# RWKV-7 scan in chunks: the chunk inverse applied to two factors ahead of the scan

## The chip, the cores and the metric

One core of a Trainium2 chip runs the whole kernel in float32. The metric is the device time of one execution in microseconds (us). The engines are TensorE (PE, its weight loads shown as PEld), VectorE (DVE), ScalarE (ACT), GpSimd (POOL) and SyncE (SP, which issues most transfers).

## The reference

The kernel computes one layer of a hybrid network for 512 latent and 128 context tokens of width 2048: modulation, one input projection, a bidirectional RWKV-7 branch, a bidirectional HGRN2 branch, gates, an output projection, a mixture of 16 experts, and a final norm. The change is in the RWKV-7 branch alone: 16 heads of size 64, in two directions. Each is this recurrence over the tokens:

```python
def step(s, inp):
    r_t, w_t, k_t, v_t, kk_t, a_t = inp
    sa = einsum('bhvk,bhk->bhv', s, -kk_t)
    s = (s * w_t[:, :, None, :] + sa[..., None] * (kk_t * a_t)[:, :, None, :]
         + v_t[..., None] * k_t[:, :, None, :])
    return s, einsum('bhvk,bhk->bhv', s, r_t)
```

## The kernel before, in words

The stage `stage_rwkv` takes the heads in pairs: eight rounds (`PAIRS`), one head in the upper 64 partitions and one in the lower. The 640 tokens are ten chunks of 64 (`NCH`, `L`). With the decays folded into its factors, a chunk needs products within itself and, as each token's update depends on those before it, the inverse of a triangular 64 x 64 matrix. A round has these parts, and every engine runs them in the order in which they are written out, with semaphores between them:

- *First products* (`lora`, `sums`, values turned), then a block of projection products, then `grams`: in three groups of chunks (4, 4 and 2) and for both directions, Bc with [KR0, KR1] ("g1"), Kc with [KR0, KR1] ("g2"), KR0 with Bc ("g3"), and Bc and Kc turned into BK. VectorE multiplies each result by a triangular mask on its way to SBUF (into X, AR and X), and ScalarE copies BK. KR has two halves: KR0 comes from the key direction kk, KR1 from r.
- *Inverse* (`inverse`): products of 32 x 32 tiles in five levels, the off-diagonal quarter from "far" and "corner" products. GpSimd places the diagonal quarters (L517, L519), VectorE the corner (L923). The result is in `X[d][:, c, 0, :]`.
- *Scan* (`scan`): ten steps, both directions beside each other, with direction 1 running through the chunks backwards. A step is a chain: KR0 times the state plus Ak times the values (`scan_part(..., 1)`), which ScalarE copies with its sign changed to `nR` (L817); the inverse times `nR`, which VectorE copies to `cSA` (L935); BK times `cSA`, from which VectorE makes the next state `Sc` (L943, or L940 where no state goes on) with `Ec`, the decayed old state (L949). Beside the chain stand `from_values` (what the values alone give) and `causal` with the `Rb` products, which make the outputs in PSUM banks 6 and 7 and half of a third pair.
- *End of the round*: outputs to `ysum`, norm, gate, `round_done`. The next round's first products wait for it.

`heads` (L558) issues one product for both heads of a pair, each in its own 64 x 64 quarter of the array; with `cross=1` it takes the two other quarters. Direction 0 is straight and direction 1 is crossed in most places. A product in float32 is two matmul rows in the profile, so a call of `heads` is four rows.

The input projection of the *next* round and of the gates is spread through all of this: `fill(n)` (L544) issues the next n of 224 products per round (128 x 128 weights, 320 columns), wherever the queue would wait. Seven tiles of 32 products make a round; a tile's two PSUM banks alternate between 0/1 and 2/3, and ScalarE empties them (`take_raw`, `take_gate`). The last round has only 128 of these products, as there is no next round; they run out inside its inverse. In the first seven rounds the order is 8, 8, 76 before the grams, 80 within the inverse, 5 and 5 around "far", 4 before the scan, 10, 8 and 20 after it.

The names of rows: `out<-in` lists what a product reads, moving operand first. So `psR<-Sc,KR` is KR0 times the state, `psR<-nR,X` the inverse times nR, `psR<-cSA,BK` the state's update, `psR<-Vn,AR` and `psR<-Vn,BK` are `from_values`, `psR<-AR,Vn` and `psR<-KR,Sc` `causal`, `psR<-X,cSA` the output's product with Rb. AR holds Ak and Rk.

Of the kernel before, what the change touches and what calls it, by code (L numbers as in the profile page):

```python
# [286 lines left out]
def make_masks(nc, pool, s_m, C):  # L287
# [17 lines left out]
    for d in range(2):  # L305
        link(nc.gpsimd.memset(cm[:, 3 * d, :], -1.0))
# [99 lines left out]
def stage_rwkv(nc, I, O, S):  # L406


    with ExitStack() as ctx:
# [19 lines left out]
        Bc, Kc = ([sb(f"{n}{d}", [P, NCH, L]) for d in both] for n in ("Bc", "Kc"))  # L429
        AR = [sb(f"AR{d}", [P, NCH, 2, L]) for d in both]  # L430
        X = [sb(f"X{d}", [P, NCH, 4, L]) for d in both]
        Ak, Rk = ([AR[d][:, :, i, :] for d in both] for i in range(2))
# [3 lines left out]
        Ec, nR, cSA = ([sb(f"{n}{d}", [P, L]) for d in both] for n in ("Ec", "nR", "cSA"))  # L436
# [31 lines left out]
        late_bank = lambda r: 2 * (r % 2)  # L468
        inv_copied = lambda r, q: r * INV + q + 1
# [62 lines left out]
        def _(pe):  # L532
# [28 lines left out]
            def grams(r):  # L561
                for g, (c0, n) in enumerate(GROUPS):
                    u = 2 * (3 * r + g)
                    factor = lambda d, c: KR[d][:, c].rearrange("p g l -> p (g l)")
                    cs = range(c0, c0 + n)
                    if u:
                        W("g3_taken", u)
                    for c in cs:
                        for d in both:
                            mm = heads(cols(4 + d, n, P)[:, c - c0, :], Bc[d][:, c, :], factor(d, c), cross=d)  # L570
                            if c == cs[-1]:
                                mm.then_inc(sem("g1"), 1)
                    if u:
                        W("bk_taken", u)
                    for c in cs:
                        for d in both:
                            mm = heads(cols(6 + d, n, P)[:, c - c0, :], Kc[d][:, c, :], factor(d, c))
                            if c == cs[-1]:
                                mm.then_inc(sem("g2"), 1)
                    W("m_ready", u + 2)  # L580
# [18 lines left out]
            def inverse(r):  # L599
# [4 lines left out]
                W("bk_taken", last)  # L604
                W("tt_begun", 4 * last)
# [41 lines left out]
                fill(5)  # L647
                W("far_taken", UNITS * (r + 1))
                for c in range(NCH):
# [3 lines left out]
            def scan(r):  # L653
                W("tt_placed", 12 * (r + 1))
                W("corner_placed", 4 * (r + 1))
                W("s0_in", 32 * (r + 1))
                W("tile_taken", min(first_gate(r) + 5, TILES))
                W("v_crossed", 2 * (r + 1))

                def sums_of(d, j):  # L660
                    c = order[d][j]
                    return ps[:, 6 + d, c * L:(c + 1) * L] if c < 8 else ps[:, late_bank(r) + d, HALF + (c - 8) * L:HALF + (c - 7) * L]

                def from_values(j):
                    for d in (1, 0):
                        heads(scan_part(r, d, j, 1), Ak[d][:, order[d][j], :], Vn[0][:, order[d][j], :], stop=j == 8, part=True, cross=d)
                    for d in (1, 0):
                        mm = heads(scan_part(r, d, j, 0), BK[d][:, order[d][j], 1, :], Vn[d][:, order[d][j], :], start=False, stop=False, part=True, cross=d)
                        if j == 8:
                            mm.then_inc(sem(f"r_sums{d}"), 1)  # L670

                def causal(d, j):
                    c = order[d][j]
                    heads(sums_of(d, j), Vn[0][:, c, :], Rk[d][:, c, :], start=j == 0, stop=False, part=True)
                    if j != 8:
                        heads(sums_of(d, j), Sc[d][:, j % 2, :], KR[d][:, c, 1, :], start=False, stop=False, part=True)
                for d in both:
                    heads(scan_part(r, d, 1, 0), s0[:, d, :], ci).then_inc(sem("s0_turned"), 1)
                from_values(0)
                for j in range(NCH):  # L680
                    q = j % 2
                    hs = j != 8
                    for d in both:
                        W(f"state_ready{d}", 11 * r + j + 1)
                        if hs:
                            heads(scan_part(r, d, j, 1), KR[d][:, order[d][j], 0, :], Sc[d][:, q, :], start=False, part=True, cross=d)\
                                .then_inc(sem(f"r_sums{d}"), 1)
                    causal(0, j)
                    for d in both:
                        W(f"nr_ready{d}", 10 * r + j + 1)  # L690
                        heads(scan_part(r, d, j, 2), X[d][:, order[d][j], 0, :], nR[d], start=False, part=True).then_inc(sem(f"sa_sums{d}"), 1)
                        if d == 0:
                            causal(1, j)
                    if j + 1 < NCH:
                        from_values(j + 1)
                    for d in both:
                        W(f"sa_ready{d}", 10 * r + j + 1)
                        heads(scan_part(r, d, j, 0), BK[d][:, order[d][j], 0, :], cSA[d], start=False, part=True, cross=d)\
                            .then_inc(sem(f"state_sums{d}"), 1)
                    for d in both:  # L700
                        heads(sums_of(d, j), cSA[d], Rb[d][:, order[d][j], :], start=False, part=True, cross=d).then_inc(sem("y_sums"), 1)
# [3 lines left out]
                W("y_added", 2 * r + 1)  # L705

            fill(3 * TILE)
            for r in range(PAIRS):
# [21 lines left out]
                fill(76)  # L730
# [11 lines left out]
                W("y_added", 2 * r + 2)  # L742
# [1434 lines left out]
```

## Time and profile before

| | |
|---|---|
| time, median of 3 runs | 4464.65 us (4464.39 to 4466.87) |
| the profiled execution's own time | 4468.22 us |
| its span in the trace | 4466.5 us |
| TensorE busy | 4142.5 us (93%) |
| VectorE, ScalarE, GpSimd busy | 1336.9, 476.5, 239.3 us |
| rounds of `stage_rwkv` | the last instruction of VectorE in a round (L977) starts at 426.2 us in the first and 1754.6 us in the eighth |

The span is what the trace covers, and the time of the run lies a little over it. Two matmuls in flight count once in the busy time, and a product's flight after its issue counts too, so a TensorE that waits for the result of its own last product is shown as busy.

### The profile page before, as it was taken

How to read it: one execution, taken by the hardware profiler on the slowest of the kernel's cores; microseconds unless marked ns; L12 is line 12 of the kernel's file. 1: busy time of each engine (PE TensorE's matmuls, PEld its weight loads, DVE VectorE, ACT ScalarE, POOL GpSimd, SP SyncE). 2: the span in 40 equal slices, each digit the busy share in tenths (PEclk: the TensorE clock that was granted, in tenths of full speed). 3: DMA queues.
4: the chain of work that ended last, by engine and by line, in shares of the span. 5: the costliest groups of instructions: out<-in, count | busy, mean ns of one | idle time of the engine just before them, and what ended most of it. 6: DMA issues, size and time to landing. Idle time of an engine off the chain costs nothing. (4 is left out here: it accounts for less than half of the span.)

```text
span 4466.5 us, 99115 instructions
## 1 busy us (share of the span) xinstructions
PE 4142.5 (93%) x46257; PEld 2446.3 (55%) x46257; DVE 1336.9 (30%) x2787; ACT 476.5 (11%) x920; POOL 239.3 (5%) x522
## 2 busy tenths in 40 slices
PE   5999999999999996999999879999959999999995
PEld 2667677676767765777777645544433333333331
DVE  1133352534425242244444531111130111112112
ACT  1012121212112121001111000000010000000001
POOL 0010101101010111000000000000000000000000
PEclk7999999999999997999999989999979999999997
DMA  9211111212111122212222048861159999999996
GB/s 357 65 55 47 55 57 39 59 39 66 44 54 49 40 61 61 67 50 60 55 56 61 22 163 277 274 234 61 66 228 358 381 385 401 391 387 400 385 393 268
DMA packets 414702, 733.87 MB, mean 164 GB/s; under 512 B 16270, under 2 KB 259284, under 8 KB 391380
## 3 DMA queue, kind: packets, MB, share of 16 engines
q1 hardware_dynamic: 405364, 686.12, 42.7%
q0 software_dynamic: 8928, 41.43, 3.3%
q8 instruction: 363, 5.95, 0.5%
q14 instruction: 47, 0.39, 0.0%
HBM read 686.59 MB, written 40.89 MB: 163 GB/s over the span
## 5 line engine op out<-in xcount | busy, mean ns | idle before, releaser
L544 PE MATMUL psR<-hT,slot 128*128 128x320 f32 x3584 | 1021.6, 439 | 9.3 <-PEq L346 6.2
L544 PEld LDWEIGHTS psR<-hT,slot 128*128 128x128 f32 x3584 | 666.2, 190 | 282.4 <-issue 18.3
L1123 PE MATMUL psH<-hT,slot 128*128 128x320 f32 x1536 | 427.4, 436 | 18.7 <-PEq L55 18.7
L1123 PEld LDWEIGHTS psH<-hT,slot 128*128 128x128 f32 x1536 | 288.5, 190 | 135.1 <-issue 20.1
L1123 PE MATMUL psH<-hT,whg 128*128 128x320 f32 x1024 | 283.4, 433 | 0.0
L1414 PE MATMUL psM<-branches,slot 128*128 128x512 f32 x512 | 265.5, 600 | 8.2 <-PEq L55 8.2
L1123 PEld LDWEIGHTS psH<-hT,whg 128*128 128x128 f32 x1024 | 192.4, 190 | 77.1
L2008 DVE SCALAR_TENSOR_TENSOR slot<-slot,psE 128x512 f32<-128x512 f32 (+1 forms) x32 | 16.3, 551 | 587.4 <-ACT slot L1968 587.4
L596 PEld LDWEIGHTS psR<-X 32*32 32x32 f32 x12160 | 131.9, 107 | 90.4 <-issue 89.7
L918 DVE TENSOR_TENSOR X<-X,psR 128x160 f32<-128x160 f32 x128 | 41.1, 321 | 458.4 <-ACT X L807 388.0
L596 PE MATMUL psR<-X 32*32 32x32 f32 (+1 forms) x12160 | 153.7, 200 | 22.8 <-issue 14.5
L1415 PEld LDWEIGHTS psM<-branches,slot 128*128 128x128 f32 x512 | 98.0, 191 | 123.8 <-issue 123.8
L1593 PE MATMUL psO<-slot,mergedT 128*128 128x512 f32 x360 | 158.3, 602 | 6.1 <-DMA slot<-in_w_out 5.6
L1887 PE MATMUL psE<-hT,xg 128*32 128x512 f32 x1280 | 153.6, 598 | 4.8 <-DMA hT<-in_moe_w_gate 2.8
L1887 PE MATMUL psE<-branches,xg 128*32 128x512 f32 x1280 | 153.6, 598 | 3.0 <-DMA branches<-in_moe_w_up 3.0
L1887 PE MATMUL psE<-mergedT,xg 128*32 128x512 f32 x1280 | 154.9, 602 | 0.8 <-DMA mergedT<-in_moe_w_gate 0.8
L1593 PEld LDWEIGHTS psO<-slot,mergedT 128*128 128x128 f32 x360 | 69.2, 193 | 95.1 <-issue 88.6
L1998 DVE TENSOR_TENSOR xg<-psE,A 128x384 f32<-128x384 f32 (+1 forms) x96 | 31.8, 373 | 273.4 <-PE psE L1872 273.4
L1462 DVE SCALAR_TENSOR_TENSOR slot<-gth,psM 128x512 f32<-128x512 f32 x32 | 22.0, 688 | 288.1 <-PE psM L1415 288.1
L1415 PE MATMUL psM<-branches,slot 128*128 128x128 f32 x512 | 98.8, 275 | 0.0
L1671 DVE TENSOR_TENSOR prod<-psO,g1b 128x512 f32<-128x512 f32 x20 | 13.7, 687 | 259.0 <-PE psO L1593 198.0
L1414 PEld LDWEIGHTS psM<-branches,slot 128*128 128x128 f32 x512 | 78.8, 193 | 19.1 <-issue 19.1
(375 smaller groups left out, 4863.8 us busy)
## 6 DMA issues: line engine op xcount, KB each, us to landing
slot<-in_w_in SPq DMA_DIRECT2D x83, 1024.0 KB, 5.8
hT<-in_ada_w SPq DMA_DIRECT2D x64, 1024.0 KB, 8.4
hT<-in_moe_w_gate SPq DMA_DIRECT2D x48, 1024.0 KB, 20.1
branches<-in_moe_w_up SPq DMA_DIRECT2D x48, 1024.0 KB, 19.1
mergedT<-in_moe_w_gate SPq DMA_DIRECT2D x45, 1024.0 KB, 21.3
mergedT<-in_moe_w_down SPq DMA_DIRECT2D x40, 1024.0 KB, 20.1
hT<-in_moe_w_down SPq DMA_DIRECT2D x40, 1024.0 KB, 21.9
branches<-in_moe_w_down SPq DMA_DIRECT2D x40, 1024.0 KB, 23.1
```

The source lines that it names most:

```text
L544: mm = nc.tensor.matmul(ps[:, 2 * (n % 2) + h, 0:HALF], w[n % SLOTS][:, k, :], S["hT"][:, k, h * HALF:(h + 1) * HALF], start=(k == 0), sto ...
L596: mm = nc.tensor.matmul(out[quarter[i]], lhsT(i), rhs(i), start=True, stop=True)
L918: V.tensor_tensor(X[d][:, c0:c0 + n, 2, 0:BL], X[d][:, c0:c0 + n, 2, 0:BL], cols(4 + q % 4, n, 3 * BL)[:, :, L:3 * BL], ALU.add).then_inc( ...
L1123: mm = nc.tensor.matmul(ps[:, b + h, 0:HALF], w[i][:, k, :], S["hT"][:, k, h * HALF:(h + 1) * HALF], start=(k == 0), stop=(k == KT - 1))
L1414: nc.tensor.matmul(SAMPLE(j, g), lhsT, br[:, g, k, 0:NS], start=(k == 0), stop=(k == PAIRS - 1))
L1415: mm = nc.tensor.matmul(PROMPT(j, g), lhsT, br[:, g, k, NS:T], start=(k == 0), stop=(k == PAIRS - 1))
L1462: nc.vector.scalar_tensor_tensor(out=m[:, 0:NS], in0=th[s][:, g, 0:NS], scalar=1.0, in1=SAMPLE(j, g), op0=ALU.add, op1=ALU.mult).then_inc( ...
L1593: mm = nc.tensor.matmul(ps[:, bank(n, t), :], mT[:, k, t * P:(t + 1) * P], w[i % RING][:, k % 2, :], start=(k == 0), stop=(k == KT - 1))
L1671: V.tensor_tensor(prod[u % 2][:, :], ps[:, bank(n, t), :], g1b[:, s, cut], ALU.mult).then_inc(s_p, 1)
L1887: mm = nc.tensor.matmul(ps[MS * c + 32 * t:MS * c + 32 * t + 32, g, :], xg[e % 2][:, kt, 32 * t:32 * t + 32], w[:, kk * FF + c * 512:kk * ...
L1998: V.tensor_tensor(x[:, :, cut], o[:, :, cut], bcast(A2[:, k0:k0 + n, s], w, 2), ALU.mult).then_inc(s_xm, 1)
L2008: V.scalar_tensor_tensor(out=h[:, :], in0=h[:, :], scalar=1.0, in1=ps[:, b, at:at + n], op0=ALU.add, op1=ALU.mult)\
```

## The change

- KR0 times the state and Ak times the values both went through the inverse in each step. Now a part `through_inverse` multiplies the inverse with KR0 and with Ak for all chunks, ahead of the scan, giving `WZ` (in the place of Bc and Kc). The first product of a step then gives cSA at once: WZ0 times the state plus WZ1 times the values. `nR` is gone.
- For this KR0 is turned (`kr_turned`, copied by ScalarE with the sign changed to KT_, which lies over the buffers t4 and t5), and Ak is made in turned form (AT) by a wider g3, KR0 with [Bc, Kc]; g2 computes Rk only. The causal mask for it has the other sign.
- In the scan VectorE copies cSA of direction 0, ScalarE that of direction 1 (two buffers in turn), and ScalarE makes Ec (`decay`). The initial state is turned within the inverse.
- The outputs' product with Rb of direction 1 (`crossed`) goes to a free part of the scan's own banks, one step later; all other outputs add up in banks 6 and 7. One ScalarE copy and two VectorE additions of 320 columns collect them.
- Eight projection products move from the block before the grams (76 to 68) into them and behind them (2, 2, 1 and 3). The one less before "corner" and the two less behind the scan make the three before `through_inverse`.

```diff
@@ cmask
-        link(nc.gpsimd.memset(cm[:, 3 * d, :], -1.0))
+        link(nc.gpsimd.memset(cm[:, 3 * d:3 * d + 2, :], -1.0))
@@ buffers
-        AR = [sb(f"AR{d}", [P, NCH, 2, L]) for d in both]
-        X = [sb(f"X{d}", [P, NCH, 4, L]) for d in both]
+        BC = WZ = [sb(f"BC{d}", [P, NCH, 2, L]) for d in both]
+        Bc, Kc = ([BC[d][:, :, i, :] for d in both] for i in range(2))
+        Rk = [sb(f"Rk{d}", [P, NCH, L]) for d in both]
+        KT_ = [chunks(t[:, :]) for t in (t4, t5)]
+        X = [sb(f"X{d}", [P, NCH, 5, L]) for d in both]
+        AT = [X[d][:, :, 4, :] for d in both]
+        SETS = [GROUPS, (GROUPS[1], GROUPS[0], GROUPS[2])]
+        set_bank = lambda r, d, g: (4, 2 * (1 - r % 2), 6)[g] + d
@@ TensorE, grams
-                            mm = heads(cols(6 + d, n, P)[:, c - c0, :], Kc[d][:, c, :], factor(d, c))
+                            mm = heads(cols(6 + d, n, L)[:, c - c0, :], Kc[d][:, c, :], KR[d][:, c, 1, :])
...
+                    if g == 0:
+                        W("tile_taken", first_gate(r) + 2)
+                    else:
+                        W("kr_taken", u)
+                    for c in cs:
+                        for d in both:
+                            mm = heads(cols(late_bank(r) + d, n, L)[:, c - c0, :], KR[d][:, c, 0, :], ci, cross=d)
...
+                    fill(2 if g < 2 else 1)
                     W("m_ready", u + 2)
...
-                            mm = heads(cols(4 + d, n, L)[:, c - c0, :], KR[d][:, c, 0, :], Bc[d][:, c, :], cross=d)
+                            mm = heads(cols(4 + d, n, P)[:, c - c0, :], KR[d][:, c, 0, :], wide(BC, d, c), cross=d)
@@ TensorE, inverse
-                fill(5)
+                fill(4)
                 W("far_taken", UNITS * (r + 1))
+                W("s0_in", 32 * (r + 1))
+                for d in both:
+                    heads(ps[:, 7, 256 + d * L:256 + (d + 1) * L], s0[:, d, :], ci).then_inc(sem("s0_turned"), 1)
@@ TensorE
+            def through_inverse(r):
+                W("tt_placed", 12 * (r + 1))
+                W("corner_placed", 4 * (r + 1))
+                for d in both:
+                    W(f"state_ready{d}", 11 * r + 1)
+                W("tile_taken", min(first_gate(r) + 5, TILES))
+                for g in range(3):
+                    for d in both:
+                        c0, n = SETS[d][g]
+                        for c in range(c0, c0 + n):
+                            o = cols(set_bank(r, d, g), n, P)[:, c - c0, :]
+                            heads(o[:, 0:L], KT_[d][:, c, :], X[d][:, c, 0, :], cross=d)
+                            mm = heads(o[:, L:P], AT[d][:, c, :], X[d][:, c, 0, :], cross=d)
+                        mm.then_inc(sem(f"wz_sums{d}"), 1)
@@ TensorE, a step of the scan (after)
+                    for d in both:
+                        W(f"state_ready{d}", 11 * r + j + 1)
+                        if j != 8:
+                            heads(scan_part(r, d, j, 2), WZ[d][:, order[d][j], 0, :], Sc[d][:, j % 2, :], start=False, part=True, cross=d)\
+                                .then_inc(sem(f"sa_sums{d}"), 1)
+                    if j:
+                        crossed(j - 1)
+                    for d in both:
+                        causal(d, j)
+                    for d in both:
+                        W(f"sa_ready{d}", 10 * r + j + 1)
+                        heads(scan_part(r, d, j, 0), BK[d][:, order[d][j], 0, :], at_step(cSA, d, j), start=False, part=True, cross=d)\
+                            .then_inc(sem(f"state_sums{d}"), 1)
+                    heads(sums_of(order[0][j]), cSA[0], Rb[0][:, order[0][j], :], start=False, part=True).then_inc(sem("y_sums"), 1)
+                    if j + 1 < NCH:
+                        from_values(j + 1)
@@ TensorE, the round
-                fill(76)
+                fill(68)
...
                 grams(r)
+                fill(3)
                 inverse(r)
+                fill(3)
+                through_inverse(r)
                 fill(4)
                 scan(r)
-                fill(10)
+                fill(4)
+                W("y_added", 2 * r + 2)
+                fill(4)
@@ ScalarE
+                    for d in both:
+                        W("kr_turned", (3 * r + g) * 2 + d + 1)
+                        A(KT_[d][:, c0:c0 + n, :], cols(late_bank(r) + d, n, L), ACT.Copy, scale=-1.0).then_inc(sem("kr_taken"), 1)
...
+                def decay(d, j):
+                    W(f"state_ready{d}", 11 * r + j + 1)
+                    A(Ec[d][:, :], Sc[d][:, j % 2, :], ACT.Copy, scale=etot[d][:, order[d][j]:order[d][j] + 1]).then_inc(sem(f"decayed{d}"), 1)
...
                 for j in range(NCH):
-                    for d in both:
-                        W(f"r_sums{d}", 10 * r + j + 1)
-                        A(nR[d][:, :], scan_part(r, d, j, 1), ACT.Copy, scale=-1.0).then_inc(sem(f"nr_ready{d}"), 1)
+                    W("sa_sums1", 10 * r + j + 1)
+                    A(cSA[1][:, j % 2, :], scan_part(r, 1, j, 2), ACT.Copy).then_inc(sem("sa_ready1"), 1)
+                    if ends(j):
+                        for d in both:
+                            decay(d, j + 1)
@@ VectorE
-                        V.tensor_tensor(AR[d][:, cs], two(d, 6), bcast(C["cm"][:, 3 * d + 1:3 * d + 3], n, 1), ALU.mult).then_inc(sem("g2_taken"), 1)
+                        V.tensor_tensor(Rk[d][:, cs, :], cols(6 + d, n, L), bcast(C["cm"][:, 3 * d + 2], n, 1), ALU.mult).then_inc(sem("g2_taken"), 1)
...
-                        V.tensor_tensor(X[d][:, cs, 0, :], cols(4 + d, n, L), bcast(C["cm"][:, 3 * (1 - d)], n, 1), ALU.mult).then_inc(sem("g3_taken"), 1)
+                        V.tensor_tensor(X[d][:, cs, 0:5:4, :], two(d, 4),
+                                        bcast(C["cm"][:, 3 * (1 - d):3 * (1 - d) + 2], n, 1), ALU.mult).then_inc(sem("g3_taken"), 1)
...
-                            link(V.tensor_scalar(Ec[d][:, :], Sc[d][:, q, :], etot[d][:, c:c + 1], None, ALU.mult))
```

## Rows read from the trace of the kernel before

**Rows 1.** The page, busy time of each engine over the span.
```profile
PE 4142.5 (93%) x46257; PEld 2446.3 (55%) x46257; DVE 1336.9 (30%) x2787; ACT 476.5 (11%) x920; POOL 239.3 (5%) x522
```
**Rows 2.** Windows: stretch, length, busy us of each engine, granted clock, DMA share, GB/s.
```profile
484.40:499.60 15.20, 11.43 (x401) 10.35 (x400) 8.39 (x18) 2.83 (x6) 9.67 (x24) 1.00 0.01 2
```
**Rows 3.** TensorE's waits in the stage: total us, times, longest.
```profile
PE psR L558 <- DVE AR L904: 14.6, 24, 0.7
```
**Rows 4.** Timeline, TensorE: start, length, instructions, [idle before, releaser].
```profile
308.57 2.42 PE L544 MATMUL psR<-hT,slot 128*128 128x320 f32 x8
310.92 0.89 PE L596 MATMUL psR<-X 32*32 32x32 f32 x80
...
597.08 5.65 PE L544 MATMUL psR<-hT,slot 128*128 128x320 f32 x20
602.57 1.24 PE L552 MATMUL psR<-t,bdmask 128*128 128x320 f32 x4
```
**Rows 5.** Timeline, the turned values (ten calls of `heads`).
```profile
442.02 1.38 PE L558 MATMUL psR<-cident,mix 64*64 64x64 f32 x40
```
**Rows 6.** Timeline of the grams, second and third group of a round.
```profile
493.93 0.34 PE L558 MATMUL psR<-cident,Bc 64*64 64x64 f32 x8 [0.71 <-DVE AR L904]
...
494.91 0.62 PE L558 MATMUL psR<-KR,Bc 64*64 64x128 f32 x16
495.12 1.08 ACT L796 ACTIVATE BK<-psR 128x512 f32<-128x512 f32 x2 [4.38 <-PE psR L558]
...
496.26 0.98 PE L558 MATMUL psR<-KR,Kc 64*64 64x128 f32 x14 [0.73 <-ACT BK L796]
...
499.63 0.88 PE L596 MATMUL psR<-X 32*32 32x32 f32 x80 [0.95 <-ACT BK L796]
```
**Rows 7.** Timeline of the scan, from two steps.
```profile
386.00 0.27 PE L558 MATMUL psR<-Vn,AR 64*64 64x64 f32 x2
...
386.11 0.22 PE L558 MATMUL psR<-nR,X 64*64 64x64 f32 x1
...
387.15 0.55 PE L558 MATMUL psR<-Sc,KR 64*64 64x64 f32 x6
...
387.53 0.50 ACT L817 ACTIVATE nR<-psR 128x64 f32<-128x64 f32 x2 [1.60 <-PE psR L558]
...
387.81 0.33 PE L558 MATMUL psR<-nR,X 64*64 64x64 f32 x4
...
388.26 0.51 DVE L935 COPY cSA<-psR 128x64 f32<-128x64 f32 x2 [0.42 <-PE psR L558]
...
388.56 0.53 PE L558 MATMUL psR<-cSA,BK 64*64 64x64 f32 x6
...
388.92 0.56 DVE L943 SCALAR_TENSOR_TENSOR Sc<-psR,etot,Ec 128x64 f32<-128x64 f32 x2 [0.15 <-PE psR L558]
...
389.25 0.55 PE L558 MATMUL psR<-Sc,KR 64*64 64x64 f32 x6
```
**Rows 8.** Timeline, from the inverse into the scan.
```profile
573.90 0.77 POOL L519 MEMSET X<- 32x320 f32 x2
574.95 0.27 PE L558 MATMUL psR<-cident,s 64*64 64x64 f32 x2
```
**Rows 9.** Timeline, the beginning of the grams of the second round.
```profile
484.45 1.10 PE L558 MATMUL psR<-KR,Bc 64*64 64x128 f32 x32
...
485.59 1.29 DVE L899 TENSOR_TENSOR X<-psR,cmask 128x512 f32<-128x512 f32 x2 [9.31 <-PE psR L558]
```
**Rows 10.** Timeline of the last round's inverse, TensorE, behind the last fill.
```profile
1690.57 1.92 PE L596 MATMUL psR<-X 32*32 32x32 f32 x127 [4.71 <-issue]
...
1701.91 1.42 PE L596 MATMUL psR<-X 32*32 32x32 f32 x81 [1.85 <-issue]
```
**Rows 11.** Windows of the last round; columns as in rows 2.
```profile
1690.00:1704.00 14.00, 7.34 (x482) 6.75 (x490) 2.48 (x8) 1.22 (x4) 0.00 (x0) 0.50 0.03 6
...
1713.00:1725.00 12.00, 11.88 (x336) 10.37 (x336) 7.05 (x30) 2.17 (x10) 0.02 (x1) 0.82 0.01 3
```

More of the change, by code:

```diff
@@ L468, in stage_rwkv @@
         late_bank = lambda r: 2 * (r % 2)
+        SETS = [GROUPS, (GROUPS[1], GROUPS[0], GROUPS[2])]
+        set_bank = lambda r, d, g: (4, 2 * (1 - r % 2), 6)[g] + d
+        ends = lambda j: j != 7 and j != 9
+        decays = lambda r, j: 9 * r + sum(1 for i in range(j) if ends(i)) + 1
         inv_copied = lambda r, q: r * INV + q + 1
@@ L563, in grams @@
                     u = 2 * (3 * r + g)
-                    factor = lambda d, c: KR[d][:, c].rearrange("p g l -> p (g l)")
                     cs = range(c0, c0 + n)
+                    wide = lambda t, d, c: t[d][:, c].rearrange("p g l -> p (g l)")
                     if u:
@@ L569, in grams @@
                         for d in both:
-                            mm = heads(cols(4 + d, n, P)[:, c - c0, :], Bc[d][:, c, :], factor(d, c), cross=d)
+                            mm = heads(cols(4 + d, n, P)[:, c - c0, :], Bc[d][:, c, :], wide(KR, d, c), cross=d)
                             if c == cs[-1]:
@@ L604, in inverse @@
                 W("bk_taken", last)
+                W("kr_taken", last)
                 W("tt_begun", 4 * last)
@@ L669, in from_values @@
                         if j == 8:
-                            mm.then_inc(sem(f"r_sums{d}"), 1)
+                            mm.then_inc(sem(f"sa_sums{d}"), 1)
                 def causal(d, j):
                     c = order[d][j]
-                    heads(sums_of(d, j), Vn[0][:, c, :], Rk[d][:, c, :], start=j == 0, stop=False, part=True)
+                    heads(sums_of(c), Vn[0][:, c, :], Rk[d][:, c, :], start=j in (0, 8) and d == 0, stop=False, part=True)
                     if j != 8:
-                        heads(sums_of(d, j), Sc[d][:, j % 2, :], KR[d][:, c, 1, :], start=False, stop=False, part=True)
@@ L677, in scan, with crossed @@
-                for d in both:
-                    heads(scan_part(r, d, 1, 0), s0[:, d, :], ci).then_inc(sem("s0_turned"), 1)
+                        heads(sums_of(c), Sc[d][:, j % 2, :], KR[d][:, c, 1, :], start=False, stop=False, part=True)
+                def crossed(j):
+                    c = order[1][j]
+                    o = cols(scan_bank(r, 1, j), NCH // 2, L, 3 * L)[:, c // 2, :]
+                    heads(o, cSA[1][:, j % 2, :], Rb[1][:, c, :], start=False, part=True, cross=1).then_inc(sem("y_sums"), 1)
@@ L694, in scan @@
                     if j + 1 < NCH:
                         from_values(j + 1)
[L696 to L701, printed above, removed]
@@ L704, in scan @@
                     heads(ps[:, 4 + d, 0:L], Sc[d][:, 0, :], ci).then_inc(sem("final_turned"), 1)
-                W("y_added", 2 * r + 1)
+                crossed(9)
             fill(3 * TILE)
@@ L919, in _ @@
                                             ALU.add).then_inc(sem("inv_added"), 1)
+                W("s0_turned", 2 * r + 2)
+                for d in both:
+                    V.tensor_copy(Sc[d][:, 0, :], ps[:, 7, 256 + d * L:256 + (d + 1) * L]).then_inc(sem(f"state_ready{d}"), 1)
                 W("corner", r + 1)
```

67 lines of the change are left out of this document (26 added, 41 removed).

## The prediction

> **What bounds the kernel now.** I read the page first: TensorE is busy for 93% of the span, no other engine for more than 30% [rows 1], so only what TensorE issues or waits for counts. The windows of one of the eight rounds of the stage in question (the second) have the granted clock at 1.00, its full level of 2.4 GHz, and TensorE busy for 11.4 of 15.2 us in the grams, its least filled part [rows 2]. So this stage lasts as long as TensorE's queue, which holds two kinds of time: issue of products (the projection fills above all), and stretches in which the queue waits for VectorE, ScalarE or GpSimd with nothing else to issue. The list of TensorE's waits gives the visible ones, in the grams above all: 14.6 us in 24 waits for one mask of VectorE's alone [rows 3]. The scan's are not visible there, because a product in flight counts as busy; there the timeline of a step has to be read.
>
> Two prices first. A fill product is two matmul rows: ten take 5.49 us (597.08 to 602.57), so 0.54 us each [rows 4]. A "head" (both halves of one 64-column product, four rows) costs 0.115 us when it follows others of its kind: ten take 1.38 us, 0.22 of it the flight of the last one [rows 5]. Two heads of the two directions, one straight and one crossed, use different quarters of the array and go together: eight pairs take 0.98 us (493.93 to 494.91), 0.12 a pair [rows 6]. Going from small tiles into a fill and back costs 0.19 us (310.92 - 308.57 = 2.35 for four fills, of which 2.16 is theirs) [rows 4].
>
> **The scan's step.** A step takes 2.10 us (387.15 to 389.25) [rows 7]. For direction 0: KR times state issued 387.15, ScalarE begins its negated copy 387.53, inverse times that 387.81, VectorE copies it 388.26, BK times that 388.56, VectorE makes the new state 388.92, next step 389.25. Three products of 0.36 to 0.45 to the reader, three evictions of 0.22, 0.23 and 0.28, and 0.05 to 0.07 for each hand-over: 2.10.
>
> After, one product and one eviction are gone. From the state's end: 0.05, product to reader 0.38, copy 0.23, hand-over 0.07, product to reader 0.36, state update 0.28 = 1.37 us. That is the floor. But TensorE's queue is in order at its waits: the second direction's state ends 0.28 later, its product issues at 0.33, behind it stand the previous step's crossed output and four causal heads, all straight, 0.115 each, to about 0.84. So BK's product of direction 0 issues at 0.85, not 0.73, and 0.36 + 0.28 later the state is done: 1.49. I take 1.50. The second direction (ScalarE copy to 0.95, product 1.02, VectorE from 1.48) fits in it. ScalarE's two decay copies end about 0.55 after the first state's end, long before they are read; VectorE is down to 0.8 us a step. What was Ec on VectorE (0.25 each) was already off the chain, so it gives nothing. I give all ten steps the same 0.60, the ninth too, which reads no state. **Scan: -6.0 us a round.** The turn of the initial state leaves the scan's opening, and with it one product to its reader: **-0.36**. Behind the scan the first fill waited for VectorE's addition; that now stands behind four fills (2.16 us, against one ScalarE copy and two VectorE additions that I put at 1.6 together from the widths and the 1.08 us of BK's 1024 columns [rows 6]): **-0.3**.
>
> **The product with the inverse.** Forty heads are new. They go direction by direction, so without pairing: 40 x 0.115 = 4.6, and one more change of tile shape 0.19: **+4.8**. If neighbours at the borders of sets pair, or if all paired, it would be 4.3 or 2.3; that is the lower bound. The six evictions (under 0.6 us each at 512 columns, as BK's two take 1.08 [rows 6]) are behind the next set, and the last behind the four fills that follow.
>
> **Before it.** Now nine fills (4.86 us) and the corner products stand before the scan, which opens at 574.95, when GpSimd has just ended its placing (573.90 + 0.77 = 574.67) [rows 8]. After, two of the nine are gone from here (1.08) and two heads come (0.23), so TensorE would be there at 574.1, and has to wait for GpSimd to 574.7, since the new products read the inverse: beside fills that is 1.08 - 0.2 = **+0.86**, a wait that two more fills hid.
>
> **The grams.** From 484.45 to 499.63 is 15.2 us [rows 6, 9]. Heads: Kc's product loses half its columns and the Gram with Bc doubles, but the first was unpaired and the second is paired, so 4.4 -> 2.3 and 1.1 -> 2.3; turning KR adds ten pairs, 1.2. Issue is thus unchanged near 10. What goes are waits: 0.71 in front of the turned products, 0.73 for BK, 0.95 at the end [rows 6], each with its like in the other groups. Walking the new order with the same durations: VectorE's masks take 1.29 (two of 512 columns) [rows 9] or some 0.75 (256), so with two fills before the second Gram its inputs are there. VectorE's third mask is now 512 wide; it ends 0.6 us after the turned products, and the next group's first Gram waits for it, twice; the last group waits 0.3 for BK. The three last fills cover BK's copies and GpSimd's identity. I get 16.9 us with 8 fills, 12.6 without, changes of tile shape included: **-2.6**. The fills come out of the block in front, 76 -> 68. It hides VectorE's factors, and VectorE then idles 9.31 us for TensorE's first Gram [rows 9]; 4.3 us less leaves 5.0, so nothing is uncovered. Bounds: all four waits gone -3.6, or the third mask also late for the inverse -1.5.
>
> **Supply of instructions.** In the last round, where the fills have run out, TensorE stops for "issue" after every 127 matmul rows: three such blocks from 1690.57 to 1701.91 take 3.78 us each, of which 1.92 is work [rows 10]. Each matmul row has a weight-load row, so that is 254 rows in 3.78 us. A step now holds 64 + 64 rows, in the new kernel 56 + 56; 254 rows would be 2.27 steps, 3.40 us. That is faster than this supply; the grams and the new products are just about at it (320 rows in 4.6). What was fetched ahead during fills covers part. Fully covered is 0, not at all 1.75 a round; I take **+0.4**. The Trainium skill, "Runtime: NRT & Kernel Launch", section Instruction fetch mechanics, says that crossing a fetch block costs a tail bump that is mostly hidden. By it this term would be 0 and the time 3 us lower; the stops in the last round do not agree with it for dense small products. By it rivals (a) and (b) below would fall away too.
>
> Sum for a round: -6.0 - 0.36 - 0.3 + 4.8 + 0.86 - 2.6 + 0.4 = -3.2 us. Seven rounds: -22.4. In the last one the clock is at 0.50 from 1690 to 1704 and at 0.82 in the 12 us in which the scan opens, which is 4.3 us more at half speed [rows 11]. The new products meet these (2.1 us more, and 0.65 for an eviction that no fill hides), the scan behind them escapes them (0.8 more saved), and the wider addition at the end shows 0.3; the wait for GpSimd is nothing new there: about -1.9. Together -24 us. Against the profiled execution's own 4468.22 (its span of 4466.5 and 1.7 around it): 4444; against the median of 4464.65, which is 3.6 lower, **4440**.
>
> **Rivals.** (a) Supply binds the scan at the last round's average: a step is 3.78 / 2.27 = 1.67 us. Scan -4.4 instead of -6.0, the new products +0.15 more, no 0.4: -1.85 a round, time 4450. For it: the blocks of [rows 10]; against: fills go before, and 4.71 us passed before the first of those blocks, so supply there was at its worst. (b) It ends slower: the present step of 2.10 us is itself set by supply, 256 rows per 4.2 us. Then a step with 7/8 of the rows is 1.84, the scan gives 2.6, the new products take 5.25 and the grams 1.1 more: 1.6 a round the wrong way, 4477. It decides above about 4.0 us per 254 rows. For it: 4.2 is not far from 3.78, and every step is alike. Against: in the step each product follows its releaser by 0.05 to 0.07, and no "issue" stands there. (c) Straight and crossed heads do not go together in the new order: 14 x 0.115 = 1.61 plus the second state's wait, 1.75 a step; scan -3.5 and, at that pace, no 0.4: -1.1 a round, 4456. Against: a crossed product (Vn with AR) starts at 386.00, ahead of the straight one (nR with X) at 386.11 that stands before it in the program [rows 7]. (d) More than I think: step at the floor of 1.37, all new heads paired, all gram waits gone, no lack of supply: -1.3 - 2.3 - 1.0 - 0.4 = -5.0 a round on top, 4400; a part of that gives 4425.
>
> **Numbers.** Forecast 0.58 (own range 4430 to 4448), (a) 0.14, (b) 0.10, (c) 0.08, (d) 0.10. The range 4420 to 4457 leaves out (b) and the best part of (d). A difference under 0.2% (9 us) can't be told from none. Faster: the forecast, (d), most of (a), a third of (c): 0.83; same 0.07; slower 0.10.
>
> **What would show it.** Scan steps 1.50 us apart; 4.6 us for 160 matmul rows reading the inverse; about 0.9 us of idle before them, released by GpSimd; waits in the grams for VectorE's third mask of about 0.6 twice a round; grams 16.9 us with ten fill rows inside and six behind; no idle before the block of first products. I'm wrong if steps stand near 1.67 or "issue" idle appears inside them, if the new products run at half price, or if VectorE reaches its factors after TensorE.

## The result and the profile after

The changed kernel takes 4439.2 us (median of 4 runs, 4434.8 to 4442.4), beside 4465.8 us of the kernel before on the same chip: ratio 0.994, 95% interval 0.9925 to 0.9956. It is faster by 0.6%, or 26.6 us; forecast were 4440 us and a gain of 24. The profiled execution has a span of 4440.5 us and a time of its own of 4442.4.

First the page, the line that answers to [rows 1]:

```profile
PE 4133.5 (93%) x47537; PEld 2444.1 (55%) x47537; DVE 1293.5 (29%) x2587; ACT 528.5 (12%) x1048; POOL 239.5 (5%) x522
```

TensorE has 1280 matmuls more and is busy 9 us less. Both are small beside 4440, so the page says only that nothing else became the bound. TensorE's waits from 190 to 1760 us, the stretch of the eight rounds (total us, times, longest), answer to [rows 3]:

```profile
PE psR L614 <- issue: 14.9, 10, 4.1
PE psR L566 <- DVE X L956: 7.1, 16, 0.4
PE psR L566 <- POOL X L527: 5.2, 7, 2.8
PE psR L566 <- issue: 4.3, 12, 0.6
...
PE psR L566 <- DVE Sc L992: 3.7, 15, 0.3
```

The 14.6 us of 24 waits for VectorE's mask (AR) are gone, and so are the waits for ScalarE's BK. New are 16 waits of 0.45 us for the wider third mask (L956), seven for GpSimd in front of the products with the inverse (six of 0.4 us and, in the last round, one of 2.8), and 12 stops for "issue" at `heads` (L566), of which the trace before had none.

**The grams** of the second round, TensorE's timeline, against [rows 6, 9]:

```profile
481.33 1.96 PE L566 MATMUL psR<-KR,BC 64*64 64x128 f32 x62
483.08 0.27 PE L566 MATMUL psR<-cident,KR 64*64 64x64 f32 x2
...
483.75 1.34 PE L552 MATMUL psR<-hT,slot 128*128 128x320 f32 x4
485.02 1.10 PE L566 MATMUL psR<-BC,KR 64*64 64x128 f32 x32
485.95 1.11 PE L566 MATMUL psR<-cident,BC 64*64 64x64 f32 x64
487.50 1.96 PE L566 MATMUL psR<-KR,BC 64*64 64x128 f32 x62 [0.45 <-DVE X L956]
...
493.68 1.35 PE L566 MATMUL psR<-KR,BC 64*64 64x128 f32 x30 [0.45 <-DVE X L956]
...
497.04 1.88 PE L552 MATMUL psR<-hT,slot 128*128 128x320 f32 x6
498.86 0.89 PE L614 MATMUL psR<-X 32*32 32x32 f32 x80
```

From 481.33 to 498.86 is 17.53 us, in all eight rounds alike, with eight fills in it (4.3 us at 0.54 each). That leaves 13.2 where it was 15.2.

**From the inverse into the scan**, the same view, against [rows 8]:

```profile
572.89 0.33 PE L566 MATMUL psR<-X,t 64*64 64x64 f32 x4 [0.39 <-POOL X L527]
573.05 0.28 PE L566 MATMUL psR<-X 64*64 64x64 f32 x4
...
573.64 0.29 PE L566 MATMUL psR<-X,t 64*64 64x64 f32 x6
...
573.75 0.22 PE L566 MATMUL psR<-X 64*64 64x64 f32 x1
...
576.62 0.28 PE L566 MATMUL psR<-X 64*64 64x64 f32 x4
576.84 2.42 PE L552 MATMUL psR<-hT,slot 128*128 128x320 f32 x8
579.19 0.34 PE L566 MATMUL psR<-Vn,BC 64*64 64x64 f32 x8
```

The forty products take 3.8 us from the first to the last. Most rows hold one head of four matmuls at 0.115 us; where a set of one direction ends and one of the other begins, straight and crossed heads run together.

**The scan**, VectorE's timeline of the same round, against [rows 7]. L983 is the copy of direction 0 to `cSA`, L992 makes the two new states:

```profile
580.48 0.47 DVE L992 SCALAR_TENSOR_TENSOR Sc<-psR,etot,Ec 128x64 f32<-128x64 f32 x2 [0.43 <-PE psR L566]
...
581.88 0.47 DVE L992 SCALAR_TENSOR_TENSOR Sc<-psR,etot,Ec 128x64 f32<-128x64 f32 x2 [0.47 <-PE psR L566]
582.60 0.23 DVE L983 COPY cSA<-psR 128x64 f32<-128x64 f32 x1 [0.24 <-PE psR L566]
583.29 0.48 DVE L992 SCALAR_TENSOR_TENSOR Sc<-psR,etot,Ec 128x64 f32<-128x64 f32 x2 [0.47 <-PE psR L566]
...
586.11 0.28 DVE L992 SCALAR_TENSOR_TENSOR Sc<-psR,etot,Ec 128x64 f32<-128x64 f32 x1 [0.46 <-PE psR L566]
...
587.78 0.48 DVE L992 SCALAR_TENSOR_TENSOR Sc<-psR,etot,Ec 128x64 f32<-128x64 f32 x2 [0.62 <-PE psR L566]
...
589.19 0.48 DVE L992 SCALAR_TENSOR_TENSOR Sc<-psR,etot,Ec 128x64 f32<-128x64 f32 x2 [0.47 <-PE psR L566]
...
591.10 0.48 DVE L992 SCALAR_TENSOR_TENSOR Sc<-psR,etot,Ec 128x64 f32<-128x64 f32 x2 [0.43 <-PE psR L566]
```

The states come 1.41 us apart (581.88, 583.29, two more to 586.11), then 1.67, 1.41, 1.91. TensorE's timeline shows what the long ones are:

```profile
582.22 0.47 PE L566 MATMUL psR<-Sc,BC 64*64 64x64 f32 x6
582.96 0.38 PE L566 MATMUL psR<-cSA,BK 64*64 64x64 f32 x6
...
585.77 0.70 PE L566 MATMUL psR<-cSA,BK 64*64 64x64 f32 x7
...
589.25 0.28 PE L566 MATMUL psR<-Vn,BK 64*64 64x64 f32 x2
589.94 0.28 PE L566 MATMUL psR<-Vn,BK 64*64 64x64 f32 x3 [0.41 <-issue]
```

At 589.94 TensorE stops in the middle of products that wait for nothing, for "issue". At 585.77 it is the same stop without a mark: a product in flight hides it, and only the row's 0.70 us in place of 0.38 tells. A round's scan, from its first product with the state to the turn of the last state, takes 14.7 us in the mean (14.3 to 15.5), where it was 20.8.

**A long stop in the first round.** Among the "far" products of the first round TensorE stops for 2.30 us. As the stop ends, the granted clock falls to 0.50 (1.2 GHz), from 377.1 to 380.6 us. First the timeline, then a window with the granted clock, 0.57 in the mean, behind the busy times:

```profile
377.51 0.32 PE L663 MATMUL psR<-cident,X 32*32 32x32 f32 x5 [2.30 <-issue]
377.76 3.79 PE L552 MATMUL psR<-hT,slot 128*128 128x320 f32 x8
...
377.00:381.00 4.00, 3.49 (x12) 2.38 (x13) 0.00 (x0) 0.44 (x1) 2.75 (x7) 0.57 0.02 4
```

The four fills take 3.79 us there, in place of 2.42. The trace before has neither the stop nor the fall in this round. All nine kernels with the new algebra are 2.1 to 4.0 us longer at this place in the first round than in their other rounds; the kernel before and e1 are not. So a stop for instructions can cost more than its own length.

**Where the 26 us are.** By the traces, the stage from its first product to the last turned state went from 1552.9 to 1531.2 us: -21.7. That is seven starts of the grams 2.9 us closer together (192.2 to 189.3) and about 1.5 in the last round, with the eight fills counted there that have moved behind the start of its grams. The other 4 us of the span are not in it: the experts' stage, no line of which is changed, took 1106.9 us in the profiled execution before and 1102.5 after, and 1100.0 to 1103.4 in those of the nine kernels below. The other stages behind `stage_rwkv` differ by up to 4 us in single executions too, and nearly cancel.

### The profile page after: what moved, and what is told of

It is laid out like the page before. It is cut to its first block and busy times, and to the rows that moved or that the text cites. A ratio compares the mean times of both kernels' runs of the same rounds, so it can differ in the third digit from the quotient of the medians.

```text
span 4440.5 us, 101627 instructions
## 1 busy us (share of the span) xinstructions
PE 4133.5 (93%) x47537; PEld 2444.1 (55%) x47537; DVE 1293.5 (29%) x2587; ACT 528.5 (12%) x1048; POOL 239.5 (5%) x522
## 5 line engine op out<-in xcount | busy, mean ns | idle before, releaser
L552 PE MATMUL psR<-hT,slot 128*128 128x320 f32 x3584 | 1034.9, 441 | 6.2 <-PEq L346 6.2
L2052 DVE SCALAR_TENSOR_TENSOR slot<-slot,psE 128x512 f32<-128x512 f32 (+1 forms) x32 | 16.3, 550 | 584.6 <-ACT slot L2012 584.6
L1459 PEld LDWEIGHTS psM<-branches,slot 128*128 128x128 f32 x512 | 98.0, 191 | 123.9 <-issue 123.9
L2012 ACT ACTIVATE slot<-psE 128x512 f32<-128x512 f32 x16 | 9.6, 597 | 722.7 <-PE psE L1936 722.7
L846 ACT ACTIVATE X<-psR 128x320 f32<-128x320 f32 (+1 forms) x128 | 51.7, 404 | 352.0 <-PE psR L614 352.0
## 6 DMA issues: line engine op xcount, KB each, us to landing
hT<-in_moe_w_gate SPq DMA_DIRECT2D x48, 1024.0 KB, 19.2
mergedT<-in_moe_w_gate SPq DMA_DIRECT2D x45, 1024.0 KB, 20.8
```

Source lines behind the costliest of these rows:

```text
L552: mm = nc.tensor.matmul(ps[:, 2 * (n % 2) + h, 0:HALF], w[n % SLOTS][:, k, :], S["hT"][:, k, h * HALF:(h + 1) * HALF], start=(k == 0), sto ...
L846: A(X[d][:, c0:c0 + n, 1, 0:w], cols(4 + q % 4, n, 3 * BL)[:, :, 0:w], ACT.Copy).then_inc(sem("inv_copied"), 1)
L1459: mm = nc.tensor.matmul(PROMPT(j, g), lhsT, br[:, g, k, NS:T], start=(k == 0), stop=(k == PAIRS - 1))
L2052: V.scalar_tensor_tensor(out=h[:, :], in0=h[:, :], scalar=1.0, in1=ps[:, b, at:at + n], op0=ALU.add, op1=ALU.mult)\
```

## The experiments

"Stage" is read from each trace as just told (single executions; the last round and the stops for "issue" move it by a few us). Grams (up to the first product of the inverse), forty products (from the first issued to the last) and scan are us in a round: the first is alike in all rounds within 0.06, the others are means over the first seven. The kernels ran in different calls: the kernel before took 4465.8 us beside the changed one, 4468.2 beside e1, e2, e3 and e5, 4470.7 beside e4, e6, e7 and e8, and 4466.5 beside e9. So times of different calls are compared by their ratios.

| kernel | time, us | ratio to before, 95% | stage | grams | forty products | scan |
|---|---|---|---|---|---|---|
| before | 4465.8 | | 1552.9 | 15.19 | | 20.81 |
| after | 4439.2 | 0.9940 (0.9925 to 0.9956) | 1531.2 | 17.53 | 3.95 | 14.74 |
| e1, fills alone | 4449.5 | 0.9960 (0.9946 to 0.9974) | 1536.6 | 17.23 | | 20.81 |
| e2, fills in front | 4458.8 | 0.9977 (0.9967 to 0.9987) | 1544.7 | 14.30 | 3.92 | 14.43 |
| e3, paired | 4429.9 | 0.9916 (0.9900 to 0.9933) | 1521.5 | 17.53 | 2.99 | 14.52 |
| e5, more rows | 4462.6 | 0.9993 (0.9983 to 1.0002) | 1553.7 | 17.53 | 4.01 | 17.83 |
| e6, fewer rows | 4427.5 | 0.9907 (0.9891 to 0.9924) | 1520.1 | 17.53 | 3.98 | 13.55 |
| e7, fill split | 4434.3 | 0.9919 (0.9903 to 0.9936) | 1524.5 | 16.67 | 3.85 | 14.90 |
| e8, causal later | 4441.4 | 0.9935 (0.9919 to 0.9952) | 1533.7 | 17.53 | 3.96 | 14.61 |
| e4, three edits | 4424.1 | 0.9894 (0.9878 to 0.9911) | 1519.8 | 16.67 | 3.07 | 14.84 |
| e9, summed Rk | 4417.2 | 0.9894 (0.9877 to 0.9910) | 1508.0 | 16.70 | 2.76 | 13.99 |

**e1, the eight fills alone**, on the kernel before: what of the gain has nothing to do with the algebra?

```diff
@@ grams, ahead of W("g2_taken"), and the round
+                    fill(2 if g < 2 else 1)
-                fill(76)
+                fill(68)
                 grams(r)
+                fill(3)
```

> The kernel before, with only the eight projection products moved: 2, 2 and 1 of them in front of the wait for VectorE's second mask in each group of the grams, 3 behind the grams, 68 in the block in front. My account of the grams: the waits of 0.71, 0.71, 0.41 and 0.95 us there are covered, those for BK (0.30 and 0.73) stay, four changes of tile shape cost 0.1 to 0.19 each. About -2.1 us a round, -17 us in all, about 0.996 of before. Rival: the waits only move (VectorE's masks are late for the next product instead), then less than 0.5 us a round, and the products with the inverse and the shorter chain have earned the whole change.

The scan is as before, and the grams take 17.23 - 4.3 = 12.9 us without the fills, 2.3 less than before. TensorE's timeline shows which wait stays:

```profile
482.65 0.34 PE L558 MATMUL psR<-cident,Bc 64*64 64x64 f32 x8
...
490.95 0.98 PE L558 MATMUL psR<-KR,Kc 64*64 64x128 f32 x14 [0.73 <-ACT BK L798]
...
495.38 0.80 PE L597 MATMUL psR<-X 32*32 32x32 f32 x72
```

The waits for AR ([rows 3]) and for BK at the inverse ([rows 6]) are filled, the one for BK between groups stays. So -16.3 us of the stage and 0.4% of the time come from eight products that stand elsewhere, without a new algebra. This is as expected (-17 us, 0.996).

**e2, the algebra without them:** the changed kernel with its eight fills back in front.

```diff
-                    fill(2 if g < 2 else 1)
-                fill(68)
+                fill(76)
                 grams(r)
-                fill(3)
                 inverse(r)
```

> The changed kernel with all eight projection products back in the block in front (76, none inside or behind the grams). The grams then take their 10 us of issue plus uncovered waits for VectorE's first mask, third mask and GpSimd's identity. My account: the gain of the change shrinks by 2.5 to 3.5 us a round, 20 to 28 us, so nearly equal to the kernel before. Rival (the scan earned it all): within 8 us of the changed kernel.

-8.2 us of the stage, half of what the fills alone give. The grams are 14.30 us, 0.9 shorter than before even so, but two waits stand in them and behind them (waits, 190 to 1760 us):

```profile
PE psR L613 <- POOL X L518: 12.7, 8, 1.7
PE psR L566 <- DVE X L954: 5.7, 14, 0.4
```

Without the last three fills, the inverse waits 1.6 us a round for GpSimd's identity, which the grams before had covered. The two parts nearly add up: -16.3 - 8.2 = -24.5 against -21.7 for both. The expectation of no gain at all was too low: the ratio is 0.9977, clear of 1, and the fills are worth 13.5 us of the stage on top of the algebra, not 20 to 28.

**e3, the forty products paired:** direction by direction becomes chunk by chunk, both directions beside each other.

```diff
-                    for d in both:
-                        c0, n = SETS[d][g]
-                        for c in range(c0, c0 + n):
+                    n = SETS[0][g][1]
+                    for i in range(n):
+                        for F, at in ((KT_, 0), (AT, L)):
+                            for d in both:
+                                c = SETS[d][g][0] + i
...
```

> The changed kernel with the forty products that read the inverse issued in turns, direction 0 then direction 1, so that a straight and a crossed one go together. They take 3.8 us now; a pair of the grams takes 0.12, so 20 pairs take 2.4. My account: -1.4 us a round, -11 us in all, as their evictions are covered by the four projection products behind. Rival (supply of instructions binds there: 320 rows at 3.78 us for 254 are 4.8 us): no gain, and idle marked issue appears among them or at the scan's start.

In TensorE's timeline a row now holds a pair, about 0.12 us to the next:

```profile
570.11 0.34 PE L566 MATMUL psR<-X,t 64*64 64x64 f32 x8 [0.40 <-POOL X L527]
570.27 0.30 PE L566 MATMUL psR<-X 64*64 64x64 f32 x8
570.39 0.30 PE L566 MATMUL psR<-X,t 64*64 64x64 f32 x8
...
572.60 2.42 PE L552 MATMUL psR<-hT,slot 128*128 128x320 f32 x8
```

Four of the first seven rounds have 2.34 or 2.43 us for the forty, as this one. The others have 3.6 to 4.3, and there the stops stand:

```profile
PE psR L566 <- issue: 7.3, 11, 1.6
```

The stops at `heads` grew from 4.3 to 7.3 us. Pairing is worth 9 to 10 us; eight rounds of 3.80 - 2.34 would be 12, and the stops keep the rest.

**e5 and e6, more and fewer rows in the scan** tell whether the stops come from the number of instructions in a given time. e5 adds four crossed products per step, beside the chain. e6 leaves out the products of Vn with Rk, two per step.

```diff
@@ e5, behind BK's product of direction 1
+                        for i in range(4 * (j != 7)):
+                            heads(scan_part(r, 1, j + 1, 1), KR[0][:, order[0][j], 1, :], Vn[0][:, order[0][j], :],
+                                  start=False, part=True, cross=1)
@@ e6, causal
-                    heads(sums_of(c), Vn[0][:, c, :], Rk[d][:, c, :], start=j in (0, 8) and d == 0, stop=False, part=True)
...
```

> The changed kernel with four added products in each of eight scan steps, crossed ones of 64 columns behind from_values, into a part of the next step's bank that nobody reads; their quarters of the array are free there and nothing waits for them. A step then issues 144 rows in place of 112. If supply of instructions is 254 rows in 3.78 us: steps of about 2.1 us in place of 1.41 to 1.5, with idle marked issue in them, the scan 4 to 5.5 us longer, 30 to 44 us in all (less by what is fetched ahead). If only the chain and the order of the queue count: the scan is longer by at most 0.15 us a step, 10 us in all, and no idle marked issue is added.

> The changed kernel without the products of the values with Rk in the scan (their part of the outputs is left out): a step issues 96 rows in place of 112. The queue then no longer holds BK's product back, so a step goes from 1.41 to about 1.35, and 254 rows last 2.65 steps, 3.6 us, near the supply of 3.78, so that few stops are left: the scan about 13.4 to 13.7 us in place of 14.7, -8 to -10 us in all. If the stops in the scan have nothing to do with rows: the scan 14.1, -4 us.

TensorE's waits for issue at `heads` in e5 (190 to 1760 us), and a window over its second round's scan; the x are the numbers of matmuls and of weight loads:

```profile
PE psR L566 <- issue: 20.9, 32, 1.1
...
580.20:597.90 17.70, 15.36 (x669) 14.47 (x668) 6.64 (x29) 6.92 (x26) 0.00 (x0) 1.00 0.02 4
```

The same window of the changed kernel:

```profile
579.10:594.00 14.90, 13.92 (x540) 12.48 (x540) 6.53 (x28) 7.04 (x26) 0.00 (x0) 1.00 0.01 4
```

And of e6:

```profile
577.00:591.00 14.00, 13.60 (x459) 11.08 (x461) 6.53 (x28) 6.92 (x26) 0.00 (x0) 1.00 0.02 4
```

Rows over time: e6 gets 254 rows in 3.87 us and has no stop there; the changed kernel 254 in 3.50, with one to three longer steps in each round's scan; e5 254 in 3.36, with a stop in about every second step. e5's steps between stops are 1.41 to 1.51 us and those with one 1.9 to 2.9. e6's steps are 1.38 apart and its scan is 13.51 us in seven of eight rounds, in the expected 13.4 to 13.7. So the stops come with the number of rows in a given time: e5's 256 rows more per round (128 matmuls and their weight loads) make a step between stops at most 0.1 longer and cost 3.1 us, the rest of it in stops. This lies between the two expectations, 4 to 5.5 us if supply sets the pace of every step and at most 1.5 if it sets none. Counting blocks shows why: in e5's second round, 256 instructions of TensorE's queue take 2.65, 3.18, 3.73, 3.46 and 3.61 us. The first two are short, as if instructions lay ready from the time of the fills (no row shows where they are), and the later ones are near the 3.78 of [rows 10].

**e7, one fill of two moved** behind the turned products, in the first two groups, to be there when the third mask is late.

```diff
-                    fill(2 if g < 2 else 1)
+                    fill(1)
...
+                    if g < 2:
+                        fill(1)
```

> The changed kernel with one of the two projection products in the grams' first two groups moved behind the turned products. The two waits of 0.45 us for VectorE's third mask vanish, the first mask is still in time (it is ready 2.4 us after a group's start, the second Gram then issues at about 3.0), two changes of tile shape come in: grams 17.0 in place of 17.5 us, -4 us in all. Rival: VectorE is the chain there, and the grams stay at 17.5.

Grams 16.67 us and no wait for the third mask left: -0.86 a round, all of both waits, at no price in front of the second Gram. The stage is 6.7 shorter, the time 4.9, which the intervals do not separate from the changed kernel.

**e8, the chain let through first:** direction 1's causal products go behind direction 0's BK product, which had to wait for them in the queue.

```diff
-                    for d in both:
-                        causal(d, j)
+                    causal(0, j)
...
+                        if d == 0:
+                            causal(1, j)
```

> The changed kernel with direction 1's causal products behind direction 0's update of the state in each step of the scan. By my forecast the order of the queue holds that update back. The trace after shows it issued 0.13 us behind its copy, 0.06 more than a plain hand-over, so a step that no stop touches goes from 1.41 to 1.35. But 254 rows are then 3.06 us of such steps against a supply of 3.78, so the scan as a whole stays at 14.3 to 14.8 us and the time within 3 us. If the queue is what counts, scan 14.1 and -5 us.

The undisturbed step falls to 1.38, the scan only from 14.74 to 14.61, and the time not at all (0.9935 of before, where it was 0.9940). Ten steps shorter by 0.03 would be 0.3 us a round, less than the means of one and the same scan differ by (14.43 in e2 to 14.90 in e7), so this run agrees with stops that take back what the chain gains, but does not show it by itself.

**e4, the edits of e3 and e7**, with one fill from behind the forty products put in front of them against the wait for GpSimd.

```diff
@@ beside the diffs of e3 and e7
-                fill(3)
-                through_inverse(r)
                 fill(4)
+                through_inverse(r)
+                fill(3)
```

> The changed kernel with three edits that my account calls free: the products with the inverse in turns (measured: the forty take 2.34 us in place of 3.8 in four rounds of eight), one of the two projection products in the grams' first two groups moved behind the turned products (covers the two waits of 0.45 us for VectorE's third mask), and four in front of the products with the inverse with three behind (covers the 0.4 us for GpSimd). Terms: -1.4 + 0.2 for supply, -0.9 + 0.4 for two more changes of tile shape, -0.4: about -2.0 us a round, 4424 beside 4440, 0.990 of before. If supply eats what is saved, no better than the pairing alone (0.9916).

4424.1 us, 0.9894 of before, where the changed kernel has 0.9940. The waits from 190 to 1760 us:

```profile
PE psR L616 <- issue: 18.5, 14, 4.8
PE psR L566 <- issue: 9.0, 14, 1.6
```

The waits for VectorE's mask and for GpSimd (but for the last round's) are gone, 10 us together, and 8 us are back as stops for issue in these two places (27.5 in place of 19.2).

**e9, fewer rows with all outputs:** Rk of direction 1 is added to direction 0's once a round, on VectorE, so that one product with Vn in a step replaces two. On top of e4.

```diff
+                W("rk_summed", r + 1)
...
-                    heads(sums_of(c), Vn[0][:, c, :], Rk[d][:, c, :], start=j in (0, 8) and d == 0, stop=False, part=True)
+                    if d == 0:
+                        heads(sums_of(c), Vn[0][:, c, :], Rk[0][:, c, :], start=j in (0, 8), stop=False, part=True)
@@ VectorE, behind the grams
+                V.tensor_tensor(Rk[0][:, :, :], Rk[0][:, :, :], Rk[1][:, :, :], ALU.add).then_inc(sem("rk_summed"), 1)
```

> The three edits at once and, with them, one product less in each step: VectorE adds direction 1's Rk to direction 0's once a round, behind the grams where it is idle, and the values go through the sum of both (the outputs add both up anyway). A step issues 104 rows in place of 112, so 254 rows are 2.44 steps, 3.4 us of undisturbed steps against a supply of 3.78, where 112 rows gave 3.2. My account: fewer and shorter stops, the scan 14.0 to 14.2 us in place of 14.7 to 14.9, -4 to -6 us beside the three edits alone: about 4419 beside 4440, ratio to before 0.988 to 0.989. If the stops do not hang on rows, the ratio stays at 0.9894.

```profile
PE psR L616 <- issue: 13.3, 8, 5.0
PE psR L566 <- issue: 4.5, 8, 1.2
```

Both stops are smaller than in e4, the steps 1.38, the scan 14.0 in place of 14.8 and the stage 11.8 us shorter. The time is 4417.2, the lowest of all, 49 us under the kernel before in the same call; but its ratio is e4's, which is the number expected for stops that do not hang on rows. So between these two the times show no gain, and only the traces do.

## Why the prediction was right, and where not

The forecast was -3.2 us a round; it was -2.9. By its terms:

- **The scan's step.** Forecast 1.50, measured 1.41. From the state's end to the product 0.06 (one state takes 0.28 by the row at 586.11, so 582.16 to 582.22), product 0.38, copy 0.23, hand-over 0.13 (582.83 to 582.96), product 0.33, state 0.28. The rule held: the queue does hold BK's product back behind the causal heads, but for 0.06 us beyond the usual hand-over, where I had put 0.12 (e8, which took it out of the way, gained 0.03); and the product was 0.03 shorter. Over ten steps that makes -7.0, one more than the -6.0.
- **Supply.** Forecast +0.4 a round. Without stops the scan would take some 13.9 us (its steps of 1.41, and 1.25 for the ninth), so the stops in it are 0.9. Another 0.15 is in the forty products, and 0.6 around "far", nearly all of it in the first round: the stop of 2.30 us and the half clock behind it. Together that is 1.6, so this term was mis-sized by 1.2; the half clock was not thought of. One of my own signs of being wrong, "issue" idle inside the steps, did appear. Rival (a) names the right cause and prices it too high for the scan: in e5's second round the later blocks do take 3.5 to 3.7 us, but the first two are quicker, and a scan of the changed kernel crosses only three or four. Rival (b) fell: the step with 7/8 of the rows takes 1.41 us and not 1.84, so the old step of 2.10 was not set by supply. The Trainium skill, "Runtime: NRT & Kernel Launch", section Instruction fetch mechanics, has blocks of 256 instructions, which agrees with where the stops fall (below), and calls their cost mostly hidden, which e5 and e6 contradict for products as dense as these.
- **The products with the inverse**, +4.8: the forty took 3.8 (3.95 with the stops) and not 4.6, because neighbours at the borders of sets pair, a case that I had named, priced at 4.3 and not taken. Together with the changes of tile shape, the turn of the initial state and the wait for GpSimd in front, forecast 0.86 beside the fills, it is +5.0 without stops where 5.66 was forecast. The visible wait is 0.39.
- **The grams**, -2.6: measured -2.0. The waits for VectorE's third mask are there twice, 0.45 for 0.6. What was off is the issue, "unchanged near 10": a group of four has 1.75 (481.33 to 483.08), 0.67, 0.93 and 1.10, so 4.45, and 2.5 such are 11.1. The old grams too were over 11: 15.2 us less some 3.8 of waits.
- **Opening and end**: -0.35 and -0.24, forecast -0.36 and -0.3. The fills in front of the grams were not missed there; no wait for VectorE's factors came.
- **The last round**: -1.5, forecast -1.9. Its supply is as before, blocks of about 127 matmuls 3.7 to 3.9 us apart in TensorE's timeline:

```profile
1671.58 1.93 PE L614 MATMUL psR<-X 32*32 32x32 f32 x128 [1.27 <-issue]
1675.48 1.92 PE L614 MATMUL psR<-X 32*32 32x32 f32 x127 [1.97 <-issue]
1679.19 1.92 PE L614 MATMUL psR<-X 32*32 32x32 f32 x126 [1.79 <-issue]
```

Rival (c) fell: crossed and straight heads do go together. The total came out closer than its parts, and that is luck: the steps gave 1.0 more a round than forecast and the products with the inverse 0.7, while supply cost 1.2 more and the grams gave 0.6 less. The stage gave 21.7 of the 24 forecast, and 4 of the 26.0 in the span are from the experts' stage, which the change does not touch. Nothing here shows why that stage was longest in the profiled execution before.

## What to carry to other kernels

Moving independent work into a queue's waits gave about two thirds of this gain (16.3 us of the stage alone, 13.5 on top of the algebra), and the new algebra a third (8.2 alone, 5.4 on top of the fills); try the first alone before paying for the second. When a chain of small products is shortened, count matmul and weight-load rows per microsecond: steps without a stop ask for 254 rows in 3.2 us in the changed kernel, 3.4 in e9 and 3.65 in e6, and only e6's scans are all but free of stops. Past that border a shorter chain (e8) gave nothing that could be measured, while fewer instructions shortened the scan (e6, e9). A stop can lie under a product in flight, so read step distances and not only the list of waits.

## What the runs showed of the hardware

- Counted in TensorE's matmuls, weight loads and semaphore instructions, the stops for "issue" in the stage lie whole blocks of 256 behind one another, within one instruction: all 12 in the trace before, 23 of 24 in the one after, 45 of 46 in e5's. The hidden stop at 585.77 stands at the same place of its block. Single blocks are passed far faster without a stop (one in 1.12 us in the trace before); several dense ones in a row are not. The rate is no constant: starved blocks took 3.5 to 4.0 us in the last round before, the blocks behind the first in e5's scans 3.2 to 4.0.
- The granted clock can fall behind a stop: to 0.50 from 377.1 to 380.6 us in the trace after, at the stop of 2.30 us in the first round, and from 889.1 to 892.6, behind one of 1.89 us at 888.0. It need not: e3 has a stop of 2.11 us in the first round (376.7) and a clock of 1.00 behind it. The trace before, whose longest stop in the first seven rounds is 1.42 us, has no such fall there.
- Products in different quarters of the array start out of program order ([rows 7]), and pair wherever they are neighbours, also at a border that nobody meant as a pair (573.64 to 573.81 in the trace after).
- ScalarE's decay copy, with its scale read per partition, takes 0.34 us in the mean and 0.59 for two at 64 columns, beside 0.22 for a plain copy from PSUM; it reads SBUF, so the difference is not that of the scale alone. It lay off the chain, as VectorE's had.
